# Windowed attention beside projections: order of the merge weights, PSUM banks, and four filler matmuls

## The diff under test

It makes four edits. In steps not divisible by three, the projection units exchange their banks (7 and one of the scores' banks). In step 8 ScalarE waits for "shifted" and takes the exponential ahead of emptying the transposes, and VectorE computes "shifted" ahead of emptying them. In steps 2 and 5 VectorE splits the projection's chunks ahead of emptying the transposes, as it does in the other steps. The four fillers ahead of `aproj` go; the five behind it stay.

```diff
     key, u0, u1 = BESIDE.get(x, ("ga", 4, 4))
     other = 2 * ((x + 1) % 2)
-    return key, u0, u1, [{u0: other}.get(u, 7) for u in range(u1)]
+    banks = {u0: 7, u0 + 1: other} if x % 3 else {u0: other, u0 + 1: 7}
+    return key, u0, u1, [banks.get(u, 7) for u in range(u1)]
...
             a.act(K.lse3[:, :, :, :], K.den3[:, :, :, :], ACT.Ln, key="lse")
-            act_turn_weights(K, a, "win", x - 1, js[x - 1])
             a.wait_ge(K.dve, "shifted")
             a.act(K.wt3[:, :, :, :], K.wt3[:, :, :, :], ACT.Exp, key="wt")
+            act_turn_weights(K, a, "win", x - 1, js[x - 1])
...
-        if x < 9 and x not in (2, 5):
-            dve_project(K, v, key, u0, u1)
-        if 1 <= x <= len(js):
-            dve_turn_weights(K, v, "win", x - 1, js[x - 1])
-        if x in (2, 5):
+        if x < 9:
             dve_project(K, v, key, u0, u1)
         if x == 8:
             v.recip(K.rd3[:, :, :, :], K.den3[:, :, :, :])
...
                 v.tt(wt[:, n], lse[:, n], mx[:, :, :], ALU.subtract, key="shifted" if n == 2 else None)
+        if 1 <= x <= len(js):
+            dve_turn_weights(K, v, "win", x - 1, js[x - 1])
         if x >= 2:
             dve_values(K, v, "win", x - 2, js[x - 2], wt if x >= 9 else None)
...
     pe_turn(K, pe, "oT", lambda j, i: K.og[:, 0, i, 128 * j:128 * j + 128], 4, "lo")
-    pe.idle(6, 4)
     pe_rows(K, pe, "aproj", lambda k, i: pair((K.low, K.lowl), k, i), 4, block=ready(K, pe, "oT"))
```

## What the kernel has to compute

```python
def dilated_window_attention(q, k, v, dil, n_back):
    ...
    m = jnp.max(scores, axis=-1, keepdims=True)
    p = jnp.exp(scores - m)
    den = jnp.sum(p, axis=-1, keepdims=True)
    o = jnp.einsum('znhqk,znkhd->znqhd', p / den, vc)
    lse = (m + jnp.log(den))[..., 0]
    ...
def attn_branch(q, k, v, q_norm_g, k_norm_g):
    ...
    wts = jax.nn.softmax(jnp.stack(lses, axis=0), axis=0)
    o = jnp.einsum('gbsh,gbshd->bshd', wts, jnp.stack(outs, axis=0))
...
    merged = (jax.nn.sigmoid(g_ssd) * (y_ssd @ w_ssd_proj[l])
              + jax.nn.sigmoid(g_attn) * (y_attn @ w_attn_proj[l]))
    x = x + merged @ w_out[l]
```

## Baseline

| | |
|---|---|
| median of 3 runs | 2071.61 us (2071.59 to 2072.07) |
| profiled execution, its own time / its span | 2072.07 us / 2070.3 us |
| PE (matmul) busy | 1975.6 us, 95% |
| DVE (VectorE) busy | 1659.4 us, 80% |
| ACT (ScalarE) busy | 1303.7 us, 63% |

### One profiled run, no edit

The page is one execution under the profiler, slowest core; times in us unless marked ns, Lnnn a source line. Parts: engine busy times, 40 slices in busy tenths (PEclk is TensorE's granted clock), DMA queues, the critical chain, the costliest instruction groups (busy, mean ns, idle before and its releaser), DMA issues. The chain is left out here.

```text
span 2070.3 us, 28098 instructions
## 1 busy us (share of the span) xinstructions
PE 1975.6 (95%) x11173; PEld 1699.6 (82%) x11173; DVE 1659.4 (80%) x2110; ACT 1303.7 (63%) x1943; POOL 0.2 (0%) x4
## 2 busy tenths in 40 slices
PE   7879999988999999999999999989999999999999
PEld 4768788877878888888888888869988789979997
DVE  5876898677779989998999899978755667767884
ACT  2644543366677777787878787856565745536663
POOL 0000000000000000000000000000000000000000
PEclk8988999999999999999999999999999999999999
DMA  8625699731269989998999899955422444334553
GB/s 314 241 86 192 261 365 350 273 148 41 103 233 367 360 335 357 371 357 332 359 356 370 325 363 358 356 184 186 163 102 102 163 163 144 123 104 145 188 186 111
DMA packets 70809, 498.76 MB, mean 241 GB/s; under 512 B 8080, under 2 KB 8336, under 8 KB 11408
## 3 DMA queue, kind: packets, MB, share of 16 engines
q1 hardware_dynamic: 69952, 494.28, 64.3%
q10 hardware_dynamic: 720, 2.62, 0.4%
HBM read 495.82 MB, written 1.05 MB: 240 GB/s over the span
## 5 line engine op out<-in xcount | busy, mean ns | idle before, releaser
L345 DVE TENSOR_TENSOR wlo<-ring,whi 128x1024 fp32r<-128x1024 f32 (+1 forms) x845 | 1015.5, 1216 | 234.4 <-ACT whi L393 214.0
L393 ACT ACTIVATE whi<-ring 128x1024 fp32r<-128x1024 f32 (+1 forms) x845 | 884.8, 1054 | 470.1 <-PE ps L237 385.2
L237 PE MATMUL ps<-whi,hT 128*128 128x256 f32 (+2 forms) x944 | 316.6, 335 | 10.8 <-DVE hTl L299 4.3
L237 PE MATMUL ps<-wlo,hT 128*128 128x256 f32 (+2 forms) x944 | 311.7, 330 | 0.0
L237 PE MATMUL ps<-whi,hTl 128*128 128x256 f32 (+2 forms) x944 | 311.5, 330 | 0.0
L237 PE MATMUL ps<-whi,xg 128*128 128x512 f32 (+1 forms) x768 | 289.3, 377 | 1.3 <-DVE wlo L345 1.1
L237 PE MATMUL ps<-whi,xgl 128*128 128x512 f32 (+1 forms) x768 | 285.8, 372 | 0.0
L237 PE MATMUL ps<-wlo,xg 128*128 128x512 f32 (+1 forms) x768 | 285.5, 372 | 0.0
L237 PE MATMUL ps<-whi,hf 128*128 128x512 f32 x528 | 208.3, 394 | 4.8 <-DVE wlo L345 3.1
L237 PEld LDWEIGHTS ps<-whi,hT 128*128 128x128 f32 x944 | 182.0, 193 | 33.0 <-DVE wlo L345 7.1
L237 PE MATMUL ps<-wlo,hf 128*128 128x512 f32 x528 | 205.7, 390 | 0.0
(11 more groups left out here) (299 smaller groups left out, 2597.4 us busy)
## 6 DMA issues: line engine op xcount, KB each, us to landing
ring<-in_wstream SPq DMA_DIRECT2D x462, 1024.0 KB, 4.9
ring<-in_wstream SPq DMA_DIRECT2D x4, 832.0 KB, 5.4
modrow<-in_gates ACTq DMA_DIRECT2D x3, 512.0 KB, 6.8
ring<-in_wstream SPq DMA_DIRECT2D x6, 256.0 KB, 2.6
cst<-in_cst SPq DMA_DIRECT2D x1, 1028.0 KB, 7.7
x<-in_x SPq DMA_DIRECT2D x1, 1024.0 KB, 13.1
work<-in_bias ACTq DMA_DIRECT2D x2, 512.0 KB, 5.4
ring<-in_wstream SPq DMA_DIRECT2D x2, 512.0 KB, 3.8
```

What stands on the lines that cost most here:

```text
L237: i = self.e.matmul(out, lhsT, rhs, start=start, stop=stop, skip_group_check=True)
L345: i = self.e.tensor_tensor(K.wlo[:, q % NS, 0:cols], src, hi.bitcast(F32), ALU.subtract)
L393: i = self.e.activation(K.whi[:, q % NS, 0:cols], K.ring[:, m % RING, at:at + cols], ACT.Copy)
```

## Measured

Change in run time: +0.69%.

The changed kernel takes 2086.07 us (median of six runs, 2083.93 to 2087.9) against 2071.66 us (2069.45 to 2074.18) for the kernel before on the same chip: a ratio of 1.0069, 95% interval 1.0057 to 1.0083, so it is slower by 0.69%.

The account below looks back on a forecast made before the run. It took TensorE to bound most of the stage, with VectorE's chain setting the end of step 8. The terms 0 + 0.5 + 1.7 made 2.2 us slower: 2073.8 us, range 2070.3 to 2077.0.

Parts of the forecast that it names:

- the new banks: Steps 0 to 7: little to free, put at 0, with up to 1 us of new waits before the next scores.
- VectorE's order in steps 2 and 5: Steps 2 and 5: TensorE hardly waits through steps 0 to 7, so little to free; put at 0.
- step 8: Banks 4 and 5 come free about 2 us later, TensorE idles about 2.4 us, values start later; 0.5 us slower.
- the missing fillers: Ahead of the merge's product: TensorE idles about 2 us, the clock falls behind it; 1.7 us slower.

## Review

### Why the prediction was wrong

The prediction put the new banks and VectorE's order in steps 2 and 5 at 0, step 8 at 0.5 us and the missing fillers at 1.7 us: 2073.8 us, with a range up to 2077.0. The kernel took 2086.07 us, 14.4 us more than the one before. The main cause is the two terms put at 0: TensorE came to wait for PSUM banks that had not been emptied, and the clock fell behind two of these waits. With the new banks alone the kernel was slower by 0.25% (0.15 to 0.36), and in its trace the stretch up to the scores of step 6 took 4.3 us longer; with the order of steps 2 and 5 alone it was slower by 0.26% (0.16 to 0.35), and that stretch took 5.7 us longer.

- **"through steps 0 to 7 it hardly waits, so new banks and the order in steps 2 and 5 have little to free."** This is the step that failed. It is true that there was little to gain, but it does not follow that there was little to lose. Before, TensorE waited for no bank in these steps, and the prediction did not ask, bank by bank, who wants it next and who empties it last.
- **The new banks, put at 0 to 1 us.** The prediction saw only that a projection unit in a scores bank must be emptied before the next scores; that cost 0.76 us in step 2. (A unit stood in a scores bank before, too; new is that it is the last of its step.) It missed the larger case: step 0 ends with a unit in bank 7, and step 1 now begins with one in bank 7. ScalarE empties the bank only behind eight exponentials and two conversions of weights, so TensorE waited 2.35 us, and the granted clock fell to 1.2 GHz behind that. Five filler matmuls in the wait kept the clock up and took 1.51 us off step 1; 2.40 us stayed. The freed bank 7 gave 0.4 us back in step 3, and 4.3 us remained. The Trainium skill ("TensorE: Matmul & The Clock Gate", section "A second HAM failure mode: psum-queue depth-cycling") describes a kernel that cycles through PSUM banks and idles so often between groups of matmuls that its clock swings between two levels. Here it was one wait and not many: the mean granted clock was 0.83 in the 10 us around it, and 1.00 with the fillers.
- **The order in steps 2 and 5, put at 0.** VectorE's four splits (4.6 us) now stand ahead of its copy of the transposed weights. They are not in a hurry (before, they stood behind the copy, and TensorE waited for no split in this stage), and the copy is: it frees bank 5, which the transposes of k need at the heads of steps 3 and 6. In steps 2 and 5 alone VectorE first normalizes the next group's q and k, so it reaches the splits when the transposes are nearly done, and only behind these two steps do transposes of q and k ask for the bank at once. This is read from the program as the reason why the same order does no harm in the other steps; no run tested it. TensorE waited 2.46 and 1.38 us with this edit alone, and the stretches around them grew by 4.12 and 1.61 us. The Trainium skill ("PSUM — Partial Sum Buffer", section "Engine vs sequencer instructions") says that VectorE's queue is strictly first in, first out; the trace agrees: in the changed kernel the copy starts at 1738.62, when the fourth split ends, though the transposes it reads had ended by 1734.35.
- **Step 8, put at 0.5 us.** The mechanism was right: one idle stretch of 2.38 us (2.4 predicted) ahead of the transposes of the last job. The size was short, because the clock fell some 3 us earlier than before (its mean is 0.63 from 1812 to 1814 us with this edit alone, and 1.00 until 1816 before). So the transposes of the last job took 1.94 us in place of 1.22, and the values of job 7 started 1.3 us later and not 0.5; they took 3.52 us in place of 2.00, and VectorE waited 1.68 us for them. With this edit alone the path from the scores of step 6 to the merge's product took 45.28 us, 0.84 more than in the profiled execution before; in the five profiled kernels with the old order it took 43.03 to 44.44, so the cost lies between 0.8 and 2.3 us. The time alone (0.09%, -0.01 to 0.19) does not separate it from 0.
- **The fillers, put at 1.7 us.** Right: without them the stretch behind grew by 1.56 us, through the clock. That was in part luck: the price came from one idle stretch of 2.04 us, and another of 2.45 us in the same kernel, up to 1373.52 us, left the clock at 1.00. The time alone (0.07%, -0.03 to 0.18) does not separate it either; the windows of the clock do.

In the traces the stretches that the four edits touch grow by 12.47 us in all when each is made alone, and by 12.15 with the whole change, so the edits interact little, if at all; the variation between executions behind step 8 (up to 1.4 us) leaves no finer statement. The medians differ by 14.4 us; the profiled execution of the changed kernel was 2.5 us faster than its median, and where the other 2 us lie in the timed runs was not seen. Part of it may be the low clock in steps 9 and 10, which ended at different times in different executions: with the order of steps 2 and 5 alone the path from step 6 to the merge was 1.4 us shorter than before, in the same sequence of work.

### What to carry to other kernels

Before moving a result to another PSUM bank, or a copy behind other work, list for each bank who empties it, what stands ahead of that in its engine's queue, and who writes it next. A profile without waits says that the present order fits, not that the order is free. Work that nobody waits for (splits four chunks ahead) goes behind work that frees a bank; and where a wait of 2 us cannot be avoided, fillers that keep TensorE busy saved the clock here but not the wait (1.5 of 3.9 us).

### What the runs showed of the hardware

In this stage, idle stretches of TensorE between 1.96 and 2.46 us were each followed by a stretch at 1.2 GHz, which alone cost 1.5 us in step 1 (with the new banks) and 1.6 us in the product behind the merge (without the fillers). The 1.60 us at the head of step 0 and the 1.38 us at the head of step 6 were not: the clock was 1.00 from 1690 to 1700 and from 1790 to 1800 us. So a wait's price depended on more than its length: 2.35 us with the low clock behind it cost 3.9 us, and 1.38 us without it cost 1.6.

Nor did the length alone tell whether the clock falls. Earlier in the kernel before, TensorE was idle for 2.45 us, in a stretch with other idle time around it, and the clock stayed at 1.00 up to 1400 us:

```profile
1373.52 1.06 PE L256 MATMUL ps<-cst,x 128*128 128x128 f32 x8 [2.45 <-PEq L520]
```

```profile
1370.00:1375.00 5.00, 2.55 (x14) 1.65 (x13) 3.06 (x9) 3.74 (x8) 0.00 (x0) 1.00 0.13 49
1375.00:1380.00 5.00, 3.83 (x25) 3.41 (x24) 3.92 (x8) 1.61 (x4) 0.00 (x0) 1.00 0.45 149
```

And one idle stretch of 1.93 us, the same work in both kernels, was followed by a lower clock in the changed kernel (a mean of 0.73 from 570 to 575 us) and by none in the kernel before (1.00). What decides it, these runs do not show.
